# Ten transformer sublayers: eight pre-norms by products of ones over split squares

## What was changed

In eight of the ten pre-norms (all but those of the first two kinds of mixer), VectorE, once it has joined the two halves of the squares, splits the sum into a rounded part and a rest. TensorE multiplies both by a rounded 128x128 matrix of ones, which leaves the sum of squares of each token on all partitions of one bank. ScalarE takes the root of 128x512 into `rstd` and VectorE inverts it in place. The token sums, the spread and the copy behind it are left out.

```diff
+def spread_squares(pe, n, c):
+
+    n.skip(c.acc_ready, 5)
+    pe.wait_ge(c.ones_rounded, 1)
+    pe.wait_ge(c.acc_ready, n(c.acc_ready))
+    pe.matmul(c.m[1][:, :], c.ones_r[:, :], c.acc_hi[:, :], start=True, stop=False)
+    pe.matmul(c.m[1][:, :], c.ones_r[:, :], c.acc_lo[:, :], start=False, stop=True).then_inc(c.ssq_ready, 1)
...
     for k in range(KT):
         if k == KT - 1:
-            sum_squares(pe, n, c)
+            spread_squares(pe, n, c)
...
-    chunk_products(pe, n, c, slot_after_extra(pe, n, c), c.h_hi, c.h_lo, KT, at={1: lambda: spread(pe, n, c)})
+    chunk_products(pe, n, c, slot_after_extra(pe, n, c), c.h_hi, c.h_lo, KT)
...
+def norm_root(act, n, c):
+
+    n.skip(c.acc_ready, 2)
+    act.wait_ge(c.ssq_ready, n(c.ssq_ready))
+    act.activation(c.rstd[:, :], c.m[1][:, :], ACT.Sqrt, bias=c.eps, scale=1.0 / D).then_inc(c.std_ready, 1)
...
-    norm_copy(act, n, c)
+    norm_root(act, n, c)
...
+def norm_inverse(dve, n, c):
+    dve.wait_ge(c.std_ready, n(c.std_ready))
+    dve.reciprocal(c.rstd[:, :], c.rstd[:, :]).then_inc(c.rstd_inverted, 1)
+    dve.wait_ge(c.rstd_inverted, n(c.rstd_inverted))
...
+def join_split(dve, n, c):
+
+    dve.wait_ge(c.acc_ready, n(c.acc_ready))
+    dve.tensor_tensor(c.acc[:, 0, :], c.acc[:, 0, :], c.acc[:, 1, :], ALU.add).then_inc(c.acc_joined, 1)
+    dve.wait_ge(c.acc_joined, n(c.acc_joined))
+    dve.tensor_copy(c.acc_hi[:, :], c.acc[:, 0, :]).then_inc(c.acc_joined, 1)
+    dve.wait_ge(c.acc_joined, n(c.acc_joined))
+    dve.tensor_tensor(c.acc_lo[:, :], c.acc[:, 0, :], c.acc_hi[:, :].bitcast(F32), ALU.subtract)\
+        .then_inc(c.acc_ready, 1)
     n.skip(c.acc_ready)
...
-    norm_recip(dve, n, c)
+    norm_inverse(dve, n, c)
...
-        join_banks(dve, n, c)
+        (join_banks if norm == ODD_NORM else join_split)(dve, n, c)
...
-    join_banks(dve, n, c)
+    join_split(dve, n, c)
```

More of the change, by code:

```diff
@@ L42 @@
 N_NORMS = 10
+ODD_NORM = 2
 N_POST = 6
@@ L156, in __init__ @@
         self.rstd, o = at("rstd", [T], o)
-        self.acc, o = at("acc", [2, T], o)
+        AC = o
+        self.acc, o = at("acc", [2, T], AC)
         SC = o
         self.sq, o = at("sq", [2, T], SC)
+        self.acc_hi, _ = at("acc_hi", [T], AC + T * 4, F32R)
+        self.acc_lo, _ = at("acc_lo", [T], SC, F32R)
         VA = o
@@ L167, in __init__ @@
         self.blockones, o = at("blockones", [P], o)
+        self.ones_r, o = at("ones_r", [P], o, F32R)
         self.stat, o = at("stat", [64], o)
@@ L275, in __init__ @@
         self.ssq_ready = sem("ssq_ready")
+        self.ones_rounded = sem("ones_rounded")
+        self.acc_joined = sem("acc_joined")
+        self.rstd_inverted = sem("rstd_inverted")
         self.std_ready = sem("std_ready")
@@ L769, in join_banks @@
     dve.tensor_tensor(c.acc[:, 0, :], c.acc[:, 0, :], c.acc[:, 1, :], ALU.add).then_inc(c.acc_ready, 1)
+    n.skip(c.acc_ready)
+def join_split(dve, n, c):
[6 more added lines that the diff above has]
+        .then_inc(c.acc_ready, 1)
     n.skip(c.acc_ready)
@@ L1934, in nsa_scalar @@
     split_next(act, n, c)
-    n.skip(c.acc_ready, 2)
-    norm_std(act, n, c)
+    norm_root(act, n, c)
     act.wait_ge(c.nsa_free, n(c.nsa_free))
@@ L1939, in nsa_scalar @@
     act.dma_start(c.b_turn[:, :], a["b_turn"]).then_inc(c.turn_loaded, 16)
-    act.wait_ge(c.spread_ready, n(c.spread_ready))
-    act.activation(c.rstd[:, :], c.m[1][:, :], ACT.Copy).then_inc(c.rstd_copied, 1)
     split_next(act, n, c)
@@ L2428, in first_scalar @@
     n.skip(c.acc_ready, 2)
+    act.wait_ge(c.ones_loaded, 16)
+    act.activation(c.ones_r[:, :], c.ones[:, :], ACT.Copy).then_inc(c.ones_rounded, 1)
 def first_vector(dve, n, c, norm):
```

## What the kernel has to compute

```python
def rms_norm(x, g):
    xf = x.astype(jnp.float32)
    return xf * lax.rsqrt(jnp.mean(xf * xf, -1, keepdims=True) + EPS) * g.astype(jnp.float32)
...
def conv_ffn(h, w_gate, w_up, conv_w, conv_b, w_down):
    g = causal_dwconv(h @ w_gate, conv_w, conv_b)
    return (jax.nn.silu(g) * (h @ w_up)) @ w_down
...
    for l in range(DEPTH):
        h = swiglu(rms_norm_2(x, ffn1_norm_pre[l]), ffn1_w_gate[l], ffn1_w_up[l], ffn1_w_down[l])
        x = x + 0.5 * rms_norm_2(h, ffn1_norm_post[l])
        h = hybrid_mixer(rms_norm_2(x, mix_norm_pre[l]), positions, w_in[l],
...
        x = x + rms_norm_2(h, mix_norm_post[l])
        h = swiglu(rms_norm_2(x, ffn2_norm_pre[l]), ffn2_w_gate[l], ffn2_w_up[l], ffn2_w_down[l])
        x = x + 0.5 * rms_norm_2(h, ffn2_norm_post[l])
```

## Baseline

| | before |
|---|---|
| median of 3 runs | 3240.22 us (3236.98 to 3242.6) |
| span of the profiled execution | 3239.6 us |
| PE busy | 3184.8 us, 98% |
| PEld busy | 2619.2 us, 81% |
| DVE busy | 1177.6 us, 36% |
| ACT busy | 1176.3 us, 36% |
| POOL busy | 1462.8 us, 45% |

### Its profile

How to read it: one execution, slowest core, us unless ns; L and a number is a source line. 1 busy time by engine, 2 the same in 40 slices (tenths; PEclk the granted TensorE clock), 3 DMA queues, 4 the chain that set the end, 5 groups by cost and what they waited for, 6 DMA issues and landing times.

```text
span 3239.6 us, 39346 instructions
## 1 busy us (share of the span) xinstructions
PE 3184.8 (98%) x15820; PEld 2619.2 (81%) x15820; DVE 1177.6 (36%) x1727; ACT 1176.3 (36%) x1388; POOL 1462.8 (45%) x1112
## 2 busy tenths in 40 slices
PE   8999999999999999999999999999999999999998
PEld 7878888888888888888776888888888877788887
DVE  6534431344443112210757522114221366752212
ACT  4544432433433232322427433224322343742322
POOL 4335444433555445445460354454444373054443
PEclk9999999999999999999999999999999999999999
DMA  4212223211222222222320132222222241022222
GB/s 149 79 53 104 104 91 105 108 66 66 92 103 91 104 104 95 99 104 98 128 106 21 54 115 91 104 104 91 91 104 104 78 166 69 14 91 92 102 100 96
DMA packets 46233, 302.55 MB, mean 93 GB/s; under 512 B 5392, under 2 KB 7440, under 8 KB 10784
## 3 DMA queue, kind: packets, MB, share of 16 engines
q1 hardware_dynamic: 41040, 292.79, 25.2%
q10 hardware_dynamic: 5072, 7.96, 0.8%
HBM read 296.54 MB, written 2.10 MB: 92 GB/s over the span
## 4 chain that ended last, share of the span: by engine, by line
issue 46%; POOL 34%; PE 16%; DVE 2%; ACT 1%; DMA 0%; POOLq 0%; ACTq 0%; DVEq 0%; SPq 0%
POOL w_lo L2374 34%; PE main L424 13%; PE main L1902 1%; PE main L566 1%; ACT b_p L2056 0%; DMA stage<-in_w 0%; DVE h_lo L2435 0%; DVE b_p L2278 0%; ACT b_pT L2048 0%; PE misc L484 0%; DVE b_p L2253 0%; DVE y L886 0%; PE main L1707 0%; POOLq L2372 0%; POOLq L97 0%
## 5 line engine op out<-in xcount | busy, mean ns | idle before, releaser
L2374 POOL TENSOR_TENSOR w_lo<-stage,w_hi 128x512 fp32r<-128x512 f32 x1104 | 1457.4, 1354 | 1742.4 <-ACT w_hi L636 1742.4
L424 PE MATMUL main<-h_hi,w_lo 128*128 128x512 f32 x2456 | 962.9, 392 | 3.4 <-POOL w_lo L2374 3.1
L424 PE MATMUL main<-h_hi,w_hi 128*128 128x512 f32 x2456 | 957.5, 390 | 0.0
L424 PE MATMUL main<-h_lo,w_hi 128*128 128x512 f32 x2456 | 957.4, 390 | 0.0
L636 ACT ACTIVATE w_hi<-stage 128x2048 fp32r<-128x2048 f32 x276 | 524.6, 1910 | 417.5 <-DMA stage<-in_w 416.7
L424 PEld LDWEIGHTS main<-h_hi,w_lo 128*128 128x128 f32 x2456 | 462.1, 188 | 105.8 <-issue 7.1
L424 PEld LDWEIGHTS main<-h_hi,w_hi 128*128 128x128 f32 x2456 | 462.0, 188 | 97.1
L424 PEld LDWEIGHTS main<-h_lo,w_hi 128*128 128x128 f32 x2456 | 462.3, 188 | 94.6 <-issue 0.5
L424 PE MATMUL main<-hid_hi,w_lo 128*128 128x512 f32 x1168 | 454.5, 389 | 0.0
L424 PE MATMUL main<-hid_hi,w_hi 128*128 128x512 f32 x1168 | 454.4, 389 | 0.0
L424 PE MATMUL main<-hid_lo,w_hi 128*128 128x512 f32 x1168 | 454.4, 389 | 0.0
(11 more groups left out here) (337 smaller groups left out, 3168.7 us busy)
## 6 DMA issues: line engine op xcount, KB each, us to landing
stage<-in_w SPq DMA_DIRECT2D x276, 1024.0 KB, 4.8
x<-in_xT SPq DMA_DIRECT2D x4, 512.0 KB, 7.8
out_x<-x ACTq DMA_DIRECT2D x4, 512.0 KB, 2.7
stage<-in_w SPq DMA_DIRECT2D x4, 256.0 KB, 8.0
b_r<-sq ACTq DMA_DIRECT2D x4, 256.0 KB, 7.5
b_r<-sq ACTq DMA_DIRECT2D x4, 255.5 KB, 9.4
ev_ws<-in_ev_ws ACTq DMA_DIRECT2D x1, 512.0 KB, 7.4
b_pos<-in_pos ACTq DMA_DIRECT2D x2, 256.0 KB, 2.7
```

Source lines behind the costliest of these rows:

```text
L424: last = pe.matmul(acc[:, m, :], w[a], r[b], start=start and k == 0 and j == 0, stop=stop and k == nk - 1 and j == 2)
L2374: last = e.tensor_tensor(c.w_lo[:, s, k:k + 2, :].rearrange("p k n -> p (k n)"), c.stage[:, s, k * CW:(k + 2) * CW], c.w_hi[:, s, k:k + 2, ...
```

## Forecast, written ahead of the run

The prediction took TensorE, 98% busy, to bound the kernel: 3240 us, less 7 us saved on its stream in eight norms, plus 11 us of new wait in five, gives 3244 us, range 3235 to 3253 us.

## Timing with the edit

Change in run time: +0.25%.

The changed kernel takes 3247.51 us (median of 20 runs, 3242.9 to 3258.93) against 3240.5 us before (median of 20 runs, 3236.03 to 3245.7), a ratio of 1.0025 with a 95% interval of 1.0019 to 1.0031: slower by a quarter of a per cent. The predicted 3244 us was low by 3.5 us and its range holds the result, but its likeliest case, no change beyond 0.2%, is not what came, if by little: the interval begins at 0.19%.

A forecast was written before the change was run, and what follows sets the result against it.

The forecast's parts named there:

- likeliest case: Whole kernel: within 0.2% of before, chance 0.48; in the five norms behind a post-norm: 2.2 us of new wait each.
- TensorE sets the pace, and the change saves 0.9 us of its stream in each of eight norms: TensorE at eight norms: token sums and transposes go, two 512-column products come, net 0.9 us less each, 7 us.
- Three norms are free of a wait, five are not: VectorE's split before the products by ones: free at three norms; no slack at five behind a post-norm, 11 us.
- The new wait is 1.2 to 3.3 us, likeliest 2.2: TensorE's wait for VectorE's split in five norms: 1.2 us uncontended, 3.3 us both contended, likeliest 2.2, together 11 us.
- strongest rival: Both split operations held up behind GpSimd, 3.3 us in five norms, a microsecond in mixers: about 3250 us; slower 0.35.
- The first gate comes 1 to 3 us later, and the longer root and reciprocal cost nothing: After the norm: 512-column reciprocal of 3.3 us, first gate 1 to 3 us later, 11 us slack, counted as nothing.
- With nothing held up and part of the wait hidden it would be 3236 us: Split in the five norms uncontended and part hidden: 3236 us; faster by over 0.2% had chance 0.17.

## Afterwards

### Why the prediction was right in its sum and low in one term

The main cause of the slowdown is that TensorE stands and waits for VectorE's split of the squares in the five pre-norms behind a post-norm. A pre-norm behind a post-norm is one whose tiles VectorE still makes while TensorE multiplies them; the split is the rounding and the subtraction that VectorE does once the squares are joined. The wait for it is 14.2 us in five in the trace after, and was not there before. With the split alone put into the old kernel the time rose from 3240.1 to 3262.1 us; with the change taken out of those five norms and left in the other three the ratio to before was 0.9998 (0.9989 to 1.0007).

- *TensorE sets the pace, and the change saves 0.9 us of its stream in each of eight norms.* Right. Where no wait comes with it, the step from tile 6 to tile 7 fell from 1.04 to 0.70 us, and about 0.45 us of transposes left the next chunk: 0.8 us each. With the products put where nothing waits for the split, tile 6 to tile 7 took 0.23 us.
- *Three norms are free of a wait, five are not.* Right, and it is the step that carries the forecast. Behind a post-norm the join had ended only 0.25 us before TensorE began the sums.
- *The new wait is 1.2 to 3.3 us, likeliest 2.2.* This is the term that was mis-sized. It measured 3.1 us where the clock stayed up: 3.78 us from the last product of tile 6 to the first of tile 7, less three pitches of 0.23. The rounding took 1.38 us and the subtraction 1.63 us, both held up, where the forecast had one of them held up and one not. With GpSimd idle during the split they took 0.43 and 0.69 us, the join fell from 1.68 to 0.69 us, and the wait was gone. The forecast's own strongest rival, both operations held up fully at 3.3 us, was nearer than its likeliest case. With 5 x 3.1 in the place of 5 x 2.2 the sum would have been 3240 - 7 + 15.5, about 3248.5 us, beside 3247.5 measured.
- *The first gate comes 1 to 3 us later, and the longer root and reciprocal cost nothing.* The cost was right, the delay was not: counted from TensorE's work the first eviction, which multiplies a bank by 1/rms into the first gate, comes sooner. Before, at the last norm:

```profile
2885.23 0.40 PE L424 MATMUL main<-h_hi,w_lo 128*128 128x512 f32 x1
...
2887.89 1.22 DVE L800 TENSOR_TENSOR gate<-main,rstd 128x1024 f32<-128x1024 f32 x1 [4.88 <-ACT rstd L652]
```

It begins 2.7 us after the third chunk's first product; in the changed kernel, at the same norm, it is 1.6 us. It is 2.6 and 1.6 us as well in the three norms without a wait, so it is not TensorE's new wait that hides the reciprocal of 3.35 us. What went is the detour: before, the inverted column was ready at 2883.0, and the transposes that spread it stood behind the third chunk's first products, at 2886.62. There was slack besides: with the products by ones one chunk later, the first eviction came 6.1 us after the third chunk's first product, and the stretch from the second norm's third chunk to the third norm took 337.8 us, as before.
- *With nothing held up and part of the wait hidden it would be 3236 us.* That was too hopeful. Even with the whole wait taken away (products by ones one chunk later) the kernel took 3242.9 us, since the weights of the third chunk had been ready with hardly any slack: five waits for w_lo came in the wait's place and cost 1.4 us each, which is the 7 us that the products save.
- *The clock was left out.* In the profiled run, three of the five waits were followed by a stretch in part at 1.2 GHz, some 1.5 us each; with the waits filled by products none was. This fits the profiled execution of 3253.2 us, and the upper end of the runs: 3258.9 us, against 3251.2 with the waits filled and 3245.7 before. The part of it in the median is not settled: filled waits gave 3246.7 us, which can't be told from 3247.5. Where the split alone was added, four of five waits were followed so, and 5 x 3.0 + 4 x 1.5 make 21 of the 22 us there.

At the full clock the five norms cost 2.6 us each (the first pair of chunks is longer by that) less 0.45 us of transposes, and the three others save 0.8 us each: 10.8 - 2.4, about 8 us. The measured difference is 7 us in the medians and 8.1 by the ratio. In the profiled execution three stretches at 1.2 GHz come on top.

How the loss divides between the wait itself and the clock behind it stays open. At a mean granted clock of 0.996 five runs of the changed kernel have a median of 3243.4 us, ten of the kernel before, taken with the experiments, 3240.3 us and six with the waits filled 3248.4 us, so at an equal clock the changed kernel loses 3 us and the filled one 8. And the 22 us of the split alone, less the 7 us that the products save, would leave 15 us and not 7 to 8. The runs agree that the loss comes with the wait for the split, and not on how much of it is the pause and how much the clock.

In the mixers of the second stack TensorE's waits for other things fell from 10.0 us in all to 5.3, but the stretches that hold these two mixers, from one norm to the next, took 0.65 us more and 1.82 us less than before, of which the transposes alone are 0.9 us less. In the first of them more was run at 1.2 GHz than before. In sum next to nothing is given back there, in this one execution.

The page "SBUF — State Buffer" of the Trainium skill, section "Who interferes with whom", says that a VectorE instruction with two SBUF inputs, or a cast in a two-port mode, and a GpSimd instruction that reads SBUF exclude each other for a whole instruction. The traces agree: with GpSimd held back the join, the rounding and the subtraction took 0.69, 0.43 and 0.69 us, beside GpSimd 1.68, 1.38 and 1.63.

### What to carry to other kernels

Before an operation is put between a producer and a consumer, compare the two times at which they meet: a quarter of a microsecond of slack turned two short VectorE operations into 3 us of TensorE's wait, five times over, while what was saved on TensorE was worth 0.9 us a norm. Cost the operation as it runs beside the other engines at that very moment (here 1.4 and 1.6 us, not 0.4 and 0.7), and for each operation in the chain again. And a wait that is removed is worth only what the next one behind it leaves: look up when the following chunk's inputs are ready before counting the gain.

### What the runs showed of the hardware

- VectorE's operations on SBUF and GpSimd's hold each other up: an add of 128x512 took 0.69 us beside an idle GpSimd and 1.68 us beside a busy one, a rounding copy 0.43 and 1.38 us, an add of 128x1024 1.22 and 2.3 us. GpSimd loses too, though less: the eight operations of two chunks took 11.07 us with the split between them and 10.47 us without.
- VectorE's reciprocal of 128x512 takes 3.35 us, five times an undisturbed add of the same size, and the same in all eight norms.
- Waits of TensorE of 2.8 us in the middle of steady work were followed by a stretch in part at 1.2 GHz in three of five cases, and in four of five where the split alone was added; waits of 3.6 us (with GpSimd held back) in five of five, waits of 1.3 us (with the products by ones one chunk later) in none of five. With products in the wait it was none of five.
